# ConvFFN of a decoder trunk: up projection as seven block products, down projection held in PSUM

**Trace summary.** How to read it: one execution, slowest core, us unless ns; L and a number is a source line. 1 busy time by engine, 2 the same in 40 slices (tenths; PEclk the granted TensorE clock), 3 DMA queues, 4 the chain that set the end, 5 groups by cost and what they waited for, 6 DMA issues and landing times.

```text
span 2523.9 us, 29412 instructions
## 1 busy us (share of the span) xinstructions
PE 2415.7 (96%) x11020; PEld 1962.3 (78%) x11020; DVE 1335.3 (53%) x1508; ACT 612.0 (24%) x997; POOL 913.7 (36%) x531
## 2 busy tenths in 40 slices
PE   6999999999999999999999989998999999999996
PEld 4886787778778878888887867777788888888885
DVE  5279348816872793225443262234755555555557
ACT  4224123412431241311122042223311111111112
POOL 2355236424633562323322241222233333333333
PEclk9999999999999999999999989999999999999998
DMA  3111212121121114223342310101111111111112
GB/s 115 50 55 51 80 42 63 46 84 42 51 92 42 58 43 175 84 92 126 100 150 68 125 57 27 34 34 42 42 51 42 50 50 48 43 50 50 44 48 83
DMA packets 181398, 165.91 MB, mean 66 GB/s; under 512 B 6613, under 2 KB 143157, under 8 KB 181301
## 3 DMA queue, kind: packets, MB, share of 16 engines
q1 hardware_dynamic: 151664, 108.72, 14.1%
q10 hardware_dynamic: 29445, 55.73, 6.3%
q0 software_dynamic: 192, 0.03, 0.0%
HBM read 139.30 MB, written 25.17 MB: 65 GB/s over the span
## 4 chain that ended last, share of the span: by engine, by line
PE 83%; DVE 10%; issue 5%; ACT 2%; DMA 0%; ACTq 0%; POOL 0%; DVEq 0%; POOLq 0%; SPq 0%
PE bank L330 48%; PE bank L343 17%; PE bank L952 9%; PE bank L655 2%; DVE scores L1553 1%; DVE xs L1572 1%; PE bank L913 1%; PE bank L896 1%; DVE xdd L1556 1%; PE bank L660 1%; PE bank L602 1%; PE bank L684 1%; DVE r L1840 1%; DVE xd L1540 1%; PE bank L758 1%
## 5 line engine op out<-in xcount | busy, mean ns | idle before, releaser
L330 PE MATMUL bank<-act_hi,w_hi 128*128 128x512 f32 x1984 | 781.7, 394 | 3.2 <-DVE act_lo L1415 2.0
L330 PE MATMUL bank<-act_hi,w_lo 128*128 128x512 f32 x1984 | 773.3, 390 | 0.0
L330 PE MATMUL bank<-act_lo,w_hi 128*128 128x512 f32 x1984 | 772.8, 390 | 0.0
L522 POOL TENSOR_SCALAR w_hi<-w_raw 128x1024 fp32r<-128x1024 f32 x190 | 215.0, 1132 | 1439.2 <-PE bank L330 885.4
L524 POOL TENSOR_TENSOR w_lo<-w_raw,w_hi 128x1024 fp32r<-128x1024 f32 x190 | 518.6, 2730 | 15.9
L330 PEld LDWEIGHTS bank<-act_hi,w_hi 128*128 128x128 f32 x1984 | 373.0, 188 | 81.7 <-DVE act_lo L1415 3.2
L330 PEld LDWEIGHTS bank<-act_hi,w_lo 128*128 128x128 f32 x1984 | 372.6, 188 | 78.2
L330 PEld LDWEIGHTS bank<-act_lo,w_hi 128*128 128x128 f32 x1984 | 373.0, 188 | 76.2 <-issue 1.0
L343 PE MATMUL bank<-w_hi,act_hi 128*128 128x512 f32 x640 | 252.6, 395 | 11.3 <-DVE zs L1592 4.7
L343 PE MATMUL bank<-w_lo,act_hi 128*128 128x512 f32 x640 | 251.4, 393 | 0.0
L343 PE MATMUL bank<-w_hi,act_lo 128*128 128x512 f32 x640 | 251.4, 393 | 0.0
(11 more groups left out here) (239 smaller groups left out, 2768.2 us busy)
## 6 DMA issues: line engine op xcount, KB each, us to landing
w_raw<-in_w_in SPq DMA_DIRECT2D x72, 512.0 KB, 3.6
w_raw<-in_ffn_w_up SPq DMA_DIRECT2D x44, 512.0 KB, 3.7
gates_scratch<-gate_out ACTq DMA_DIRECT2D x48, 256.0 KB, 2.1
gate_in<-gates_scratch ACTq DMA_DIRECT2D x24, 512.0 KB, 3.3
w_raw<-in_ffn_w_down SPq DMA_DIRECT2D x22, 512.0 KB, 3.4
ssd_scratch<-zs ACTq DMA_DIRECT2D x8, 1024.0 KB, 5.7
y_in<-ssd_scratch ACTq DMA_DIRECT2D x8, 1024.0 KB, 7.4
w_raw<-in_w_branch_b SPq DMA_DIRECT2D x16, 512.0 KB, 3.9
```

The lines of the kernel that those rows point to most:

```text
L330: m = nc.tensor.matmul(bank[bk][:, 0:n], w, x, start=kt == 0 and i == 0, stop=kt == KT - 1 and i == 2)
L522: nc.gpsimd.tensor_scalar(w_hi[:, slot, :], w_raw[:, slot, :], 1.0, 1.0, ALU.mult, ALU.mult).then_inc(w_hi_done, 1)
```

**Starting point.**

| what | value |
|---|---|
| time of the runs, median | 2526.11 us |
| span of the profiled execution | 2523.9 us |
| TensorE busy | 2415.7 us, 96%, 11020 matmuls recorded |
| VectorE busy | 1335.3 us, 53% |
| ScalarE busy | 612.0 us, 24% |
| GpSimd busy | 913.7 us, 36% |
| chain that ended last | PE 83%, DVE 10%, issue 5%, ACT 2% |
| DMA | 165.91 MB, mean 66 GB/s |

**Reference program.**

```python
SEQ = 1024; D_MODEL = 1024; FFN_DIM = 2816; FFN_CONV = 3
def conv_ffn(h, w_up, conv_w, conv_b, w_down):
    up = causal_dwconv(h @ w_up, conv_w, conv_b)   # w_up (1024, 5632)
    a, b = jnp.split(up, 2, axis=-1)
    return (jax.nn.gelu(a) * b) @ w_down           # w_down (2816, 1024)
...
h = rmsnorm(x, norm_pre_ffn[l])
x = x + rmsnorm(conv_ffn(h, ...), norm_post_ffn[l])
```

**Change tried.** The input of the up projection (1024 features x 1024 tokens) and the weights of a pair of tiles are seen as 2 x 2 blocks: features in halves, tokens in halves, and tile a and tile b. The four output blocks come from seven block products (12 matmuls each, 84 for a pair) of blocks and of sums and differences of blocks (the scheme of Strassen in Winograd's form) instead of eight. The four sums T1 to T4 of the weight blocks are made by GpSimd (for the first two pairs by VectorE), the four sums S1 to S4 of the input blocks by VectorE, once. Products that enter several outputs are accumulated in one bank, with copies taken by ScalarE in between, and VectorE adds copies and banks into the up values. ScalarE now does the high parts of the weights and the last tap of the convolution, VectorE the low parts. Gated values are stored to DRAM. After all up products the down projection runs in two halves of 512 tokens, each with its eight banks accumulated over all 22 rows of tiles; weights and gated values come by DMA through six slots, are split by ScalarE and VectorE, and the residual input comes back from DRAM. The last norm of a half of the tokens follows that half.

The diff, cut to its core:

```diff
+FFN_DIM = FFN_TILES * P
+A11, A12, A22, S1, S2, S3, S4 = range(7)
+B11, B21, T1, B22, T2, T3, T4 = range(7)
+FACTORS = {1: (A11, B11), 2: (A12, B21), 6: (S2, T2), 5: (S1, T1), 7: (S3, T3), 3: (S4, B22), 4: (A22, T4)}
+CHAIN = {1: 0, 6: 0, 7: 0, 4: 0, 2: 1, 5: 2, 3: 2}
+PAIR = (1, 2, 6, 5, 7, 3, 4)
+FIRST_PAIRS = [(j, p) for two in ((1, 2), (6,), (5,), (7,), (3,), (4,)) for j in range(2) for p in two]
+PRODUCTS = FIRST_PAIRS + [(j, p) for j in range(2, FFN_TILES) for p in PAIR]
+PRODUCT_AT = {jp: n + 1 for n, jp in enumerate(PRODUCTS)}
+RAW_ORDER = (0, 1, 4, 5, 6, 7, 2, 3)
+HALF1_ORDER = (0, 4, 1, 5, 2, 6, 3, 7)
...
+DOWN_RING = 6
+D_SPLIT0, X2_LD0 = 8, 16
+Y_SQ0, Y_EV0, Y_VAR0, Y_RT0, Y_X0 = 32, 32, 34, 16, 16
+DOWN_LAST = 4
+DOWN_BANKS = (6, 7, 0, 1, 2, 3, 4, 5)
...
+        pair_at = (kv_at, r1_at)
+        p_raw = [at(f"p_raw{s}", [P, 7, HALF], pair_at[s]) for s in range(2)]
+        p_lo = [at(f"p_lo{s}", [P, 7, HALF], pair_at[s], F32R) for s in range(2)]
+        p_hi = [at(f"p_hi{s}", [P, 7, HALF], pair_at[s] + 14 * KB, F32R) for s in range(2)]
...
-            def up_loads(i, step, pair):
-                col = step * 2 * P + pair * P
-                load(i, 0, channel_tile(up, col), raw(0, KT))
-                load(i + 1, 1, channel_tile(up, col + FFN_TILES * P), raw(1, KT))
-            def down_loads(i, step):
-                rows_v = down[bass.ds(step * 2 * P, 2 * P), :].rearrange("(k p) c -> p k c", p=P)
-                for n in range(2):
-                    load(i + n, n, rows_v[:, :, n * HALF:(n + 1) * HALF], raw(n, 2))
-            up_loads(W_FFN, 0, 0)
-            up_loads(W_FFN + 2, 0, 1)
-            with sp.Fori(1, FFN_STEPS - 1) as s:
...
+            def half_pair(j, b):
+                dst = p_raw[j % 2][:, 2 * b:2 * b + 2, :].rearrange("p b (k c) -> p (b k) c", c=P)
+                col = b * FFN_DIM + j * P
+                sp.dma_start(dst, channel_tile(up, col)).then_inc((pa_in, pb_in)[b][j % 2], 16)
+            sp.wait_ge(p_mm, 16)
+            half_pair(0, 0)
+            half_pair(0, 1)
+            def load_a(j):
+                sp.wait_ge(prod, PRODUCT_AT[j - 2, 2])
+                half_pair(j, 0)
+            def load_b(j):
+                sp.wait_ge(prod, PRODUCT_AT[j - 2, 5])
+                sp.wait_ge(prod, PRODUCT_AT[j - 2, 3])
+                half_pair(j, 1)
+            def f_store(j):
+                sp.wait_ge(f_mul, j + 1)
+                sp.dma_start(f_dram[j], up_a[:, :]).then_inc(f_st, 16)
...
+            for t in range(NT - 1):
+                sp.wait_ge(o_x, 8 + t + 1)
+                sp.dma_start(x2_dram[:, t, :], r1[:, t, :]).then_inc(x2_st, 16)
+            sp.wait_ge(x2_st, 16 * (NT - 1))
+            sp.wait_ge(n_sq, NORM_T0[PRE_FFN] + NT - 1)
+            sp.wait_ge(n_xs, NORM_T0[PRE_MEM] + 4 + 3)
+            sp.wait_ge(n_xa, 8)
+            half_pair(1, 0)
+            half_pair(1, 1)
+            sp.wait_ge(o_x, 16)
+            sp.dma_start(x2_dram[:, NT - 1, :], r1[:, NT - 1, :]).then_inc(x2_st, 16)
+            load_a(2)
...
+            f_store(0)
+            for j in range(2, FFN_TILES - 2):
+                load_a(j + 2)
+                f_store(j - 1)
+                load_b(j + 2)
+            def down_load(i):
+                h, k = down_half(i)
+                sp.dma_start(d_raw[i % DOWN_RING][:, 0:DM], down[k * P:(k + 1) * P, :]).then_inc(d_in[i % DOWN_RING], 16)
+                sp.wait_ge(f_st, 16 * (k + 1))
+                sp.dma_start(d_raw[i % DOWN_RING][:, DM:DM + HALF], f_dram[k, :, h * HALF:(h + 1) * HALF]).then_inc(d_in[i % DOWN_RING], 16)
+            f_store(FFN_TILES - 3)
...
+            down_load(1)
+            f_store(FFN_TILES - 2)
+            sp.wait_ge(prod, PRODUCT_AT[FFN_TILES - 1, 4])
+            for i in range(2, DOWN_RING):
+                down_load(i)
+            sp.wait_ge(d_k, 1)
+            down_load(DOWN_RING)
+            f_store(FFN_TILES - 1)
+            sp.wait_ge(x2_st, 16 * NT)
+            sp.dma_start(x2_in[:, :, :], x2_dram[:, :, :]).then_inc(x2_ld, 16)
             out_v = out[0].rearrange("(t p) d -> p t d", p=P)
-            for t in range(NT):
-                if t < POOL_ADDS:
-                    sp.wait_ge(o_xp, t + 1)
-                else:
-                    sp.wait_ge(o_x, 16 + t - POOL_ADDS + 1)
...
-            for t in range(POOL_ADDS):
-                pool.wait_ge(o_y, 1 + t + 1)
-                nc.gpsimd.tensor_tensor(r1[:, t, :], r1[:, t, :], r2[:, t, :], ALU.add).then_inc(o_xp, 1)
+            splits(W_V, W_END)
+            def t_sums(j):
+                w = p_raw[j % 2]
+                pool.wait_ge(pa_in[j % 2], 16 * (j // 2 + 1))
+                pool.wait_ge(pb_in[j % 2], 16 * (j // 2 + 1))
+                if j >= 2:
+                    pool.wait_ge(prod, PRODUCT_AT[j - 2, 7])
+                nc.gpsimd.tensor_tensor(w[:, T3, :], w[:, B22, :], w[:, T1, :], ALU.subtract).then_inc(t_done, 1)
+                pool.wait_ge(t_done, 4 * j + 1)
+                nc.gpsimd.tensor_tensor(w[:, T1, :], w[:, T1, :], w[:, B11, :], ALU.subtract).then_inc(t_done, 1)
+                pool.wait_ge(t_done, 4 * j + 2)
+                nc.gpsimd.tensor_tensor(w[:, T2, :], w[:, B22, :], w[:, T1, :], ALU.subtract).then_inc(t_done, 1)
+                pool.wait_ge(t_done, 4 * j + 3)
+                if j >= 2:
+                    pool.wait_ge(prod, PRODUCT_AT[j - 2, 4])
+                nc.gpsimd.tensor_tensor(w[:, T4, :], w[:, B21, :], w[:, T2, :], ALU.subtract).then_inc(t_done, 1)
+            for j in range(2, FFN_TILES):
+                t_sums(j)
...
-            def first_products():
-                for half in range(2):
-                    if half:
-                        norm_transposes(PRE_FFN, r2, halves=[1])
-                    for w in range(2):
-                        pe.wait_ge(w_split, W_FFN + (w + 1))
-                        def ready(kt, half=half, w=w):
-                            if w == 0:
-                                pe.wait_ge(n_lo, NORM_G0[PRE_FFN] + 8 * half + kt + 1)
-                        channels_half(w, half, 2 * w + half, half == w, before=ready).then_inc(f_mm, 1)
...
-            def down_block(step, r, n, t, f0, begins=False):
-                pe.wait_ge(d_ad, step * 16 + (r + 1))
-                for k in range(2):
-                    fh, fl = (x[:, f0 + k, t * P:(t + 1) * P] for x in (f_hi, f_lo))
-                    wh, wl = (w[:, n, k * HALF:(k + 1) * HALF] for w in (w_hi, w_lo))
-                    for j, (x, w) in enumerate(((fh, wh), (fh, wl), (fl, wh))):
-                        m = nc.tensor.matmul(bank[4 + r % 4][:, :], x, w, start=k == 0 and j == 0,
-                                             stop=k == 1 and j == 2)
-                        if begins and k == 0 and j == 0:
-                            m.then_inc(w_begun, 1)
-                m.then_inc(d_mm, 1)
...
+            def ffn_bank(j, p):
+                return bank[3 * (j % 2) + CHAIN[p]]
+            def product(j, p):
+                ai, bi = FACTORS[p]
+                s = j % 2
+                first = p in (1, 2, 5)
+                for kt in range(4):
+                    wh, wl = (w[s][:, bi, kt * P:(kt + 1) * P] for w in (p_hi, p_lo))
+                    ah, al = (x[ai][:, kt, :] for x in (a_hi, a_lo))
+                    if j == 0 and p in (1, 2):
+                        pe.wait_ge(n_lo, NORM_G0[PRE_FFN] + 4 * (p - 1) + kt + 1)
+                    for i, (w, x) in enumerate(((wh, ah), (wh, al), (wl, ah))):
+                        m = nc.tensor.matmul(ffn_bank(j, p)[:, :], w, x, start=first and kt == 0 and i == 0,
+                                             stop=kt == 3 and i == 2, skip_group_check=True)
+                m.then_inc(prod, 1)
...
+            def half1_transposes():
...
+                        pe.wait_ge(a_raw_done, RAW_ORDER.index(4 + i) + 1)
+                    else:
+                        pe.wait_ge(a_half1, i - 3)
+                    for k in range(4):
+                        m = nc.tensor.transpose(bank[4 + i % 4][:, k * P:(k + 1) * P], r2[:, 4 + k, kt * P:(kt + 1) * P], ident[:, :])
+                    m.then_inc(n_tr, 1)
...
+            for j, p in PRODUCTS:
+                if (j, p) == (1, 1):
+                    half1_transposes()
+                if p == 1:
...
+                        pe.wait_ge(c21, j - 1)
...
+                    else:
+                        pe.wait_ge(c11, j - 1)
+                elif p == 6:
+                    pe.wait_ge(lo25, j + 1)
+                    pe.wait_ge(p1c, j + 1)
+                    if j == 0:
+                        pe.wait_ge(s_lo_done, 4)
+                elif p == 5:
...
+                        pe.wait_ge(c12, j - 1)
+                elif p == 7:
+                    pe.wait_ge(u2c, j + 1)
+                    if j == 0:
+                        pe.wait_ge(s_lo_done, 6)
+                elif p == 3:
+                    pe.wait_ge(p5c, j + 1)
+                    if j == 0:
```

(299 more changed lines are left out.)

399 lines of the change are left out of this document (219 added, 180 removed).

**Forecast.** TensorE was taken to bound the ConvFFN, so time falls with the matmul count. 2526 - 60 (matmuls) - 12 (tail) + 15 (way in) + 7 (between up and down) + 2 (residual load) = 2478 us, range 2460 to 2505.

**After the run.** Run time went down by 1.4%.

The changed kernel takes 2493.61 us (median of 4 runs, 2488.82 to 2494.43) against 2526.64 us beside it: 33 us less. The ratio estimated from all runs is 0.9863, 95% interval 0.9848 to 0.9877 (the two medians alone give 0.987). The prediction was 2478 us with a range of 2460 to 2505.

What follows compares the result with a forecast made beforehand.

Steps and rivals of the forecast that it cites:

- 264 matmuls of 0.229 us: Up projection: 12 of 96 matmuls removed in each of 22 pairs, 60 us saved while TensorE bounds the ConvFFN.
- 16.6 us of a 19.2 us pair: Pair of 84 matmuls: VectorE's taps, merges, low parts and product take 16.6 us, so TensorE still bounds it, narrowly.
- banks freed about 2 us ahead: Within a pair: the merges, followed in order, leave banks free about 2 us before TensorE wants them.
- GpSimd's four sums: Within a pair: four sums of 512 columns on GpSimd, 5.7 us.
- The tail: After the last matmul: first half's norm hidden, only one token tile left, about 9 us; 12 us saved.
- Between up and down: From up to down projection: the first down split queues behind two taps, 7 us lost.
- The 2 us allowed for the 4 MB load of the residual: Ahead of the down loads: loading 4 MB of residual costs 2 us.
- the way in: ConvFFN's start until TensorE runs on without a wait: long VectorE list beside only 14 products, 15 us lost.

**Why the prediction was right in direction, and what it mis-sized.**

**Main cause: fewer matmuls, at the same rate.** The change was said to take 264 matmuls of 0.229 us away, 60 us, since TensorE bounds the ConvFFN. That held. In the middle of the up projection TensorE is busy for 200 of 200 us before and after. With twelve unused matmuls put back into 20 of the 22 pairs the kernel took 2549.4 us instead of 2493.6, 55.8 us more, where 240 x 0.230 gives 55.2; at that it is slower than the kernel before. So the block products' saved matmuls are worth their full price, 60 us, and all the rest of the change together, the shorter tail included, took 27 of them back.

**The other engines have room.** VectorE was put at 16.6 us of a 19.2 us pair, with banks freed about 2 us ahead. Measured: 146 busy of 200 us, which is 14.1 us of a 19.3 us pair, mainly since the two taps of up_b took 1.29 us each and not 2.15. GpSimd's four sums were put at 5.7 us and took 7.5. ScalarE had no term; it is busy for 93 of 200 us. TensorE waits for none of them in a steady pair, and the merge of product 7 leaves its bank free about 2 us ahead, as forecast. With 22.07 us per 96 matmuls and 19.3 us per 84 the pair follows the matmul count.

**The tail: 12 us predicted, 13.3 measured.** Before, 20.7 us passed between the last matmul and the end, with VectorE 16.9 us busy in them; after, 7.4 us, since only one token tile's norm is left.

**Between up and down: 7 us predicted, 6.4 measured**, the first down split queued behind two taps. The 2 us allowed for the 4 MB load of the residual did not come (it took 16.1 us beside the loads, and TensorE ran on from 2236 to 2459 us); one wait of 0.45 us, for the last tile of down weights and gated values, is all there is in the down projection.

**The step that failed is the way in: 15 us predicted, about 32 measured.** Time beyond the product matmuls at 0.229 us is 96.05 - 192 x 0.229 = 52.1 us after, against 31.37 - 48 x 0.229 = 20.4 us before. The sum stopped at the 14 products of the first two pairs and put the loss on VectorE's list: the second half's transposes, pair 1's weight sums and the input sums. For that part the size was nearly right: up to the end of the 14 products, at 1826.0 us, the loss is 75.0 - 168 x 0.229 - 20.4 = 16.1 us. The other 15.6 us stand in pair 2, for which the sum had nothing. The runs showed:
- With the input sums cut to one column (18.9 us less on VectorE) the way in was 9.9 us shorter and the kernel took 2486.9 us. So the input sums are a third of the loss, and the waits of pair 2 stayed.
- Two more waits, 4.2 and 9.5 us, stand in pair 2, which the forecast took for steady. The second half of its weights can only be loaded once products 5 and 3 of pair 0 have run, and pair 0's taps, gelu, multiplication and 3.2 us store, through the one buffer up_a, stood behind pair 2's splits and ahead of the copy that TensorE waits for. With nothing but the order of those lists changed, the 9.5 us wait was gone, the way in 6.9 us shorter and the kernel at 2486.9 us.
- The granted clock falls in the way in (0.83 over it, against 0.89 before). Of the 31.7 us, 21.5 are more waits (31.6 against 10.1), and about 9 by estimate are slow matmuls: 43 spacings of 0.42 us or more, against none before. Whether such matmuls cost time depends on what follows. With four of the waits filled by idle matmuls, two groups of 24 went from 7.4 to 5.8 us, but the way in stayed at 96.1 us and the kernel at 2494.7 us: there a wait for an operand follows, and it grew by as much. With the input sums cut, two waits and the slow matmuls behind them went together, and the 9.9 us are 4.3 of waits and about 5 of slow matmuls. The slow matmuls right ahead of pair 2's loads lie on the chain that ended last (60 matmuls in 15.6 us, 1.9 more than at 0.229); what they cost is open, since the fill didn't remove them.

**The account.** From the end of the attention's product to the end of the span, in the profiled runs: -60.5 (264 matmuls), +31.7 (way in), +6.4 (between up and down), -13.3 (tail), -1.5 (a wait of 1.9 before against 0.45 after), +4.3 (matmul spacing of the rest: 0.2307 us on average after against 0.2291 before, over 2712 matmuls) = -32.9 us; measured 736.0 - 768.8 = -32.8. The +4.3 hides a larger pair, which no run explains: the up matmuls stood 0.2312 us apart in place of 0.227 (about +7, of which 1.6 are the eight slow ones behind the last wait), the down matmuls 0.230 in place of 0.233 (about -3.5). The forecast held the spacing to be the same and had no term for this. The 15.6 us by which the median missed 2478 are the 16.7 of the way in, and smaller terms that nearly cancel; that they do is luck. The -13.3 and the +6.4 are read from the traces; no run took them apart.

**What to carry to other kernels.**

Where TensorE is never idle, count matmuls first: a scheme with fewer block products pays its full arithmetic saving as long as the sums and merges fit in the shorter period, and that should be checked against the list order, as busy time alone doesn't show it. A pipeline that has to be filled with operands from a chain of engines should be priced until the stage after the fill is itself free of waits, store and buffer reuse included; here two waits that stood one stage later than the forecast looked were 13.7 of 31.6 us of waits, and reordering two lists took half of that back. A low granted clock in such a stretch is not a cost by itself: look whether a wait follows the slow matmuls.

**What the runs showed of the hardware.**

- VectorE and GpSimd slow each other. A tap (SCALAR_TENSOR_TENSOR of 1024 columns, two inputs from SBUF) took 1286 ns for up_b, where GpSimd is idle or just begins, and 2203 ns for up_a, which falls together with GpSimd's weight sums; those took 2158 ns beside it and 1299 ns alone. The same up_a tap of pair 0 took 2.25 us while GpSimd worked and 1.29 us right after GpSimd had finished. The Trainium skill, SBUF — State Buffer, section "SBUF: two separate sides", says that a VectorE operation with two SBUF inputs and a GpSimd operation that reads SBUF contend for a shared pair of ports under an exclusive lock held for the whole instruction. By that rule the one waits out the other; the durations here agree, each longer by about 0.9 us when they meet.
- TensorE's spacing at a granted clock of 1.00 isn't one number. It was 0.227 us in the old up projection (192 matmuls begun in 43.5 us), 0.233 in the old down projection (96 in 22.4 us), and in the new kernel 0.230 in both, from 2000 to 2200 us and in the down projection. I have no cause for it, and no run tested one.
- Matmuls of 512 columns stood 0.43 us apart just after the way in's waits, where the granted clock was at its low level (0.50 of full speed over the 12 matmuls from 1780.3 to 1785.5 us). The Trainium skill, TensorE: Matmul & The Clock Gate, section "Wait — 56ns, not 53.3ns?", gives 426.7 ns for 512 columns at 1.2 GHz, which agrees, and 215.7 ns for back-to-back matmuls at 2.4 GHz, which is under the 0.227 to 0.233 us seen here.
